# Two-block transformer step: where one contraction tile stands beside the first gated unit of a layer

### Which function is being tuned?

```python
def gla_chunk_scan(q, k, v, log_g, state0, with_output):
    ...
    def step(state, inp):
        qc, kc, vc, gc = inp
        b = jnp.cumsum(gc.astype(jnp.float32), axis=2)
        b_last = b[:, :, -1:, :]
        new_state = (jnp.exp(b_last[:, :, 0, :])[..., None] * state
                     + jnp.einsum('bhsk,bhsv->bhkv', kc * jnp.exp(b_last - b), vc))
        ...
        diff = jnp.where(lower_tri, b[:, :, :, None, :] - b[:, :, None, :, :], -jnp.inf)
        a = jnp.einsum('bhtk,bhsk,bhtsk->bhts', qc, kc, jnp.exp(diff))
        o = (jnp.einsum('bhts,bhsv->bhtv', a, vc)
             + jnp.einsum('bhtk,bhkv->bhtv', qc * jnp.exp(b), state))
        return new_state, o

def gla_bidir(q, k, v, lr, g, q_c, k_c, v_c, lr_c, g_c, w_gate, b_gate, norm_g, ctx_out):
    ...
    for d in range(2):
        gate_x = heads(jax.nn.log_sigmoid(lr[..., sl] @ w_gate[d] + b_gate[d]) / GLA_NORMALIZER, GLA_HEADS)
        ...
        o_x, _ = gla_chunk_scan(flip(q), flip(k), flip(v), flip(gate_x), s_c, True)
        outs_x.append(flip(o_x))
    y_x = gla_output(outs_x[0] + outs_x[1], g, norm_g)

def layer(x, ctx, ...):
    (xc_in, xc_b, xc_c, xq, xk, xv, xgq, xgk, xgv, xgg, xlr) = jnp.split(hx @ w_in, COL_SPLITS, axis=-1)
    ...
```

### What was edited?

One tile of those in front of the first unit goes into the unit: the first unit takes two tiles between its levels, as the others do. The own pairs now stand between the two output-gate tiles. ScalarE makes the first unit's factors before the output gates' tiles are copied out, VectorE clears the states and the score matrices and makes the first queries before it uses the own pairs' product, and the wait for the tiles' slots in front of that is gone. ScalarE copies out the first of the two tiles at the sixth level of the first unit.

```diff
--- before.py
+++ after.py
@@ -2443,14 +2443,14 @@
             pe.wait_ge(lr_ready, tally.next("lr_ready"))
             pe_gate(pe, tally, 0)
             pe_x_tiles(pe, tally, 2, True)
-            pe_x_tiles(pe, tally, 2, with_ctx)
+            pe_x_tiles(pe, tally, 1, with_ctx)
             for t in range(2):
                 pe_own_pairs(pe, tally, t, toks)
             pe_x_tiles(pe, tally, 1, with_ctx)
             before = None
             for i in range(4):
                 U = gated_unit(i, toks)
-                kinds = (with_ctx or i == 3,) * (1 if i == 0 else 2)
+                kinds = (with_ctx or i == 3,) * 2
                 if i < 3:
                     pe_gate(pe, tally, GATED_ORDER[i + 1])
                 for pos in range(len(LEVELS)):
@@ -2506,6 +2506,8 @@
             soft(0, tally.take("misc_done"), tally.read("misc_done"))
             for t in range(2):
                 act_proj(act, tally, gk[:, t, :], NT)
+            act_gated_factors(act, tally, gated_unit(0, toks))
+            act_gated_other(act, tally, gated_unit(0, toks))
             if layer == 0:
                 act.wait_ge(final_ready, tally.next("final_ready", KC))
                 act.dma_start(h2_kept[:, :, 0:toks], H[:, :, 0:toks]).then_inc(h2_stored, 16)
@@ -2513,8 +2515,6 @@
                 act_proj(act, tally, gg[:, t, 0:toks], toks, ACT.Silu)
             act.preload_act_table_set(LOG_EXP)
             tally.passed("misc_done", 2)
-            act_gated_factors(act, tally, gated_unit(0, toks))
-            act_gated_other(act, tally, gated_unit(0, toks))
             act.wait_ge(h2_stored, 16 * (layer + 1))
 
             def side_tile(i):
@@ -2531,8 +2531,8 @@
                         act_gated_turn(act, tally)
                     if pos == 0 and i < 3:
                         soft(i + 1, *gate)
-                    if pos == 1:
-                        side_tile(max(2 * i - 1, 0))
+                    if pos == 1 and i:
+                        side_tile(2 * i - 1)
                     if pos == 2 and i:
                         act_gated_states(act, tally)
                     if pos == 4 and i:
@@ -2540,7 +2540,7 @@
                     if pos == 4 and i < 3:
                         act_gated_factors(act, tally, after)
                         act_gated_other(act, tally, after)
-                    if pos == 5 and i:
+                    if pos == 5:
                         side_tile(2 * i)
                     if pos == 4:
                         last_masked = misc_free[ms], read
@@ -2607,6 +2607,12 @@
             for t in range(2):
                 dve.tensor_tensor(own[:, t, 0:toks], gq[:, t, 0:toks], gk[:, t, 0:toks], ALU.mult).then_inc(own_ready, 1)
             tally.passed("own_ready", 2)
+            dve.memset(gS[:, :, :], 0.0).then_inc(s_clear, 1)
+            dve.wait_ge(s_clear, tally.next("s_clear"))
+            for i in range(2):
+                dve.memset(gated_unit(i, toks)["P"], 0.0).then_inc(p_clear, 1)
+            dve.wait_ge(p_clear, tally.next("p_clear", 2))
+            dve_gated_queries(dve, tally, gated_unit(0, toks))
             for t in range(2):
                 ms = tally.take("misc_done")
                 dve.wait_ge(misc_done, tally.now("misc_done"))
@@ -2614,14 +2620,6 @@
                                          in1=oacc2[:, t, 0:toks], op0=ALU.mult, op1=ALU.mult).then_inc(misc_free[ms], 1)
                 dve.wait_ge(misc_free[ms], tally.read("misc_done"))
             skip_tiles(tally, 2)
-            for back in (1, 2):
-                dve.wait_ge(slot_free[tally.place("group", back)], tally.read("group", back))
-            dve.memset(gS[:, :, :], 0.0).then_inc(s_clear, 1)
-            dve.wait_ge(s_clear, tally.next("s_clear"))
-            for i in range(2):
-                dve.memset(gated_unit(i, toks)["P"], 0.0).then_inc(p_clear, 1)
-            dve.wait_ge(p_clear, tally.next("p_clear", 2))
-            dve_gated_queries(dve, tally, gated_unit(0, toks))
 
             def sum_values(U):
                 dve_gated_sum(dve, tally, oacc2[:, U["t"], 0:toks], toks)
```

### Where does the old version spend its time?

How to read it: one execution, slowest core, us unless ns; L and a number is a source line. 1 busy time by engine, 2 the same in 40 slices (tenths; PEclk the granted TensorE clock), 3 DMA queues, 4 the chain that set the end, 5 groups by cost and what they waited for, 6 DMA issues and landing times.

```text
span 3380.4 us, 48858 instructions
## 1 busy us (share of the span) xinstructions
PE 3242.7 (96%) x18352; PEld 2834.3 (84%) x18352; DVE 1900.3 (56%) x2868; ACT 1112.1 (33%) x1515; POOL 168.7 (5%) x78
## 2 busy tenths in 40 slices
PE   6999999999999999999899999999999999999998
PEld 3899999888788878888678768999999777678887
DVE  7664442648867668884556574653433456743334
ACT  3421212345531233223433373211212333633222
POOL 7100000000000000000011100000000012000000
PEclk8999999999999999999999999999999989999999
DMA  7333331411132234552120102333321211122222
GB/s 263 131 130 119 124 131 61 145 64 43 38 107 78 96 130 174 187 199 101 64 81 32 61 23 75 124 127 122 137 88 69 89 44 51 45 75 100 98 91 97
DMA packets 102044, 339.09 MB, mean 100 GB/s; under 512 B 10407, under 2 KB 21543, under 8 KB 100488
## 3 DMA queue, kind: packets, MB, share of 16 engines
q1 hardware_dynamic: 83276, 300.96, 24.9%
q10 hardware_dynamic: 18620, 36.11, 3.1%
HBM read 322.88 MB, written 14.16 MB: 100 GB/s over the span
## 4 chain that ended last, share of the span: by engine, by line
PE 83%; DVE 10%; ACT 3%; issue 2%; POOL 1%; DMA 1%; ACTq 0%; DVEq 0%; POOLq 0%; SPq 0%
PE ps L454 64%; PE ps L500 6%; PE ps L1181 2%; PE ps L484 2%; PE ps L2209 1%; PE ps L2792 1%; PE ps L1124 1%; PE ps L2818 1%; PE ps L2841 1%; PE ps L2196 1%; DVE gP L1497 1%; POOL ed L1772 1%; DVE wr_lo L561 1%; POOL folded L1779 1%; ACT wr_hi L551 1%
## 5 line engine op out<-in xcount | busy, mean ns | idle before, releaser
L551 ACT ACTIVATE wr_hi<-raw 128x1024 fp32r<-128x1024 f32 x388 | 411.8, 1061 | 572.5 <-PE ps L454 515.4
L561 DVE TENSOR_TENSOR wr_lo<-raw,wr_hi 128x1024 fp32r<-128x1024 f32 x348 | 426.2, 1225 | 87.6 <-ACT wr_hi L551 56.6
L979 DVE TENSOR_TENSOR ff_raw<-ps,ff_gate 128x768 f32<-128x768 f32 (+1 forms) x88 | 72.6, 825 | 576.2 <-PE ps L454 572.3
L454 PE MATMUL ps<-xx_hi,wr_hi 128*128 128x512 f32 x976 | 385.5, 395 | 1.8 <-ACT ff_gate L928 1.7
L454 PE MATMUL ps<-xx_lo,wr_hi 128*128 128x512 f32 x976 | 382.6, 392 | 0.0
L454 PE MATMUL ps<-xx_hi,wr_lo 128*128 128x512 f32 x976 | 382.5, 392 | 0.0
L454 PE MATMUL ps<-xa_hi,wr_hi 128*128 128x384 f32 x1344 | 341.0, 334 | 0.4 <-ACT ff_gate L928 0.4
L454 PE MATMUL ps<-xa_hi,wr_lo 128*128 128x384 f32 x1344 | 341.0, 334 | 0.0
L454 PE MATMUL ps<-xa_lo,wr_hi 128*128 128x384 f32 x1344 | 341.0, 334 | 0.0
L609 DVE CUSTOM_DVE_ANT_0 ps<-raw,cb 128x1024 f32<-128x1024 f32 x240 | 295.4, 1231 | 50.9 <-DMA raw<-in_mod_stream 34.3
L454 PE MATMUL ps<-hid_hi,wr_hi 128*128 128x384 f32 (+1 forms) x1056 | 316.1, 353 | 3.9 <-DVE H L1043 2.2
(11 more groups left out here) (440 smaller groups left out, 5241.9 us busy)
## 6 DMA issues: line engine op xcount, KB each, us to landing
raw<-in_stream SPq DMA_DIRECT2D x392, 512.0 KB, 3.5
raw<-in_mod_stream SPq DMA_DIRECT2D x160, 512.0 KB, 4.6
hyena_k<-fst ACTq DMA_DIRECT2D x18, 256.0 KB, 4.4
hK<-hyena_k ACTq DMA_DIRECT2D x4, 1152.0 KB, 6.6
h_kept<-H ACTq DMA_DIRECT2D x2, 2048.0 KB, 9.3
cb<-in_cb ACTq DMA_DIRECT2D x3, 1024.0 KB, 7.7
H<-in_h ACTq DMA_DIRECT2D x1, 3072.0 KB, 12.6
h_kept<-H ACTq DMA_DIRECT2D x1, 3072.0 KB, 11.5
```

The source lines that it names most:

```text
L454: last = pe.matmul(gslot(slot)[:, col:col + n], w, rhs[part], start=(bi == 0 and pi == 0), stop=(bi == len(blocks) - 1 and pi == 2))
L551: act.activation(wr_hi[:, s, :], raw[:, s % RAW, :], ACT.Copy).then_inc(tile_hi, 1)
L561: dve.tensor_tensor(wr_lo[:, s, :], raw[:, s % RAW, :], wr_hi[:, s, :], ALU.subtract).then_inc(tile_lo, 1)
L979: dve.tensor_tensor(parts(ff_raw[:, q, :], with_ctx), gparts(slot, with_ctx), parts(ff_gate[:, q, :], with_ctx), ALU.mult).then_inc(slot_f ...
```

### How long did it take before?

| | before |
|---|---|
| runs (median, lowest to highest) | 3382.49 us (3375.12 to 3390.81) |
| profiled execution, its own time | 3382.27 us |
| profiled execution, span | 3380.4 us |
| TensorE busy | 3242.7 us (96%) |
| VectorE, ScalarE, GpSimd busy | 1900.3, 1112.1, 168.7 us |
| mean granted TensorE clock | 0.978 |
| chain that ended last, by engine | PE 83%, DVE 10%, ACT 3% |

### What happened to the run time?

New time over old: 0.9944, so faster.

The changed kernel took 3365.0 us, the median of 7 runs (3357.93 to 3367.58), against 3382.49 us (median of 7, 3375.01 to 3390.81): 17.5 us less by the medians, and an estimated ratio of 0.9944 with a 95% interval of 0.9928 to 0.9961, 13 to 24 us faster.

What follows compares the result with a forecast made beforehand. TensorE was taken to bound the kernel except in the first gated unit of each second-block layer. At most 27 us of idle time and lost clock, less 3 and 2, gave 22 us back: 3360 us, range 3353 to 3377.

Steps and rivals of the forecast that it cites:

- the clock falls where the first unit's waits are: First gated unit, second-block layers: TensorE waits for VectorE's factor products between levels; granted clock halves for part of it.
- the fall reaches into the second unit: Second units: half clock lasts into them though TensorE is busy, reading 0.86 and 0.87 against 1.00 in third units.
- the preparation has to come early: First unit's preparation: done earlier on ScalarE and VectorE under remaining TensorE tiles; own pairs' products cause no wait.
- The sum of 22 us: First and second units, both layers: at most 27 us on the path, less 3 and 2, so 22 us back.
- 3 + 2 us for gaps that stay: Idle time kept: some 3 us as in the third units, another 2 us for VectorE's load in layer 1.
- the lost clock: Tile plus first unit, then second unit: 4.4 and 5.7 us in layer 0, 7.9 and 4.0 us in layer 1.
- the 5.7 us booked for that unit: Second unit of layer 0: lost clock of 0.14 x 40.90 = 5.7 us, counted as on the path.
- Some more waiting in layer 1: Layer 1: VectorE's 22 us against some 20 us of TensorE work leaves more waiting; 2 us subtracted.
- The strongest other way: Denser first unit still at half clock: moved tiles 14 us dearer against 5 us idle saved, 3391 us; chance slower 0.08.

### Why was the prediction right?

The main cause: the moved tile fills the gaps in which TensorE waited for VectorE in the first gated unit of each layer, and so its granted clock no longer falls to half there. Before, the four stretches (tile with first unit, second unit, in two layers) lost (1 - clock) x length = 4.4 + 5.7 + 7.9 + 4.0 = 22.0 us to the lower clock and 7.9 us to idle time; after, 0.05 x 37.2 = 1.9 us, in the second unit of layer 0, and 4.8 us. Of the 22.3 us by which these stretches became shorter, TensorE's busy time gave 19.2 us, for all but the same products, and its idle time 3.1 us. The number that shows the cause is not one of the change: with the tile left in front and the first unit's own tile simply computed a second time, 13.8 us more work, the kernel took 3375.97 against 3381.3 us, faster by a ratio of 0.998 (0.9967 to 0.9993), with the clock at 1.00 in all four stretches.

What the fall is, the windows of layer 0 in the kernel before show, over the end of the first unit and the beginning of the second (from 1767.6 us on):

```profile
1752.00:1757.00 5.00, 3.33 (x36) 2.54 (x34) 4.66 (x13) 1.05 (x2) 0.00 (x0) 1.00 0.01 3
1757.00:1762.00 5.00, 5.00 (x42) 4.30 (x44) 2.96 (x4) 2.04 (x4) 0.00 (x0) 0.65 0.00 0
1762.00:1767.50 5.50, 5.50 (x28) 4.53 (x26) 1.03 (x2) 0.80 (x1) 0.00 (x0) 0.50 0.00 0
1767.50:1772.00 4.50, 4.50 (x21) 2.74 (x20) 1.02 (x1) 0.00 (x0) 0.00 (x0) 0.50 0.00 0
1772.00:1777.00 5.00, 5.00 (x30) 4.47 (x28) 2.92 (x3) 0.00 (x0) 0.00 (x0) 0.65 0.00 0
```

The first number behind the length is TensorE's busy time, the third from the end the granted clock. TensorE is idle for 1.67 us of the first row and busy without a break in the others, and it runs at half clock for most of those.

One thing stays open. The useless tile closes the gaps and also raises the share of large products among the unit's small ones, so this run doesn't say which of the two holds the clock up. That a wait can bring it down by itself is seen with the tile moved and the preparation left late: the unit had the products of the changed kernel, TensorE waited once for 4.9 us, and the clock read 0.50 behind it.

Point by point:

- That the clock falls where the first unit's waits are, and that the fall reaches into the second unit: right, as the rows above show. The Trainium skill bears on it in "TensorE: Matmul & The Clock Gate", section "Part 1: The HAM clock gate": the gate sets TensorE's clock by how busy it has lately been, at one of two levels, 1.2 or 2.4 GHz. The rows agree as to the levels: half clock reads 0.50, full clock 1.00, and a window that holds both reads between them.
- That the preparation has to come early, off TensorE's path: right, and as a sum of parts it would have been wrong. The early preparation (factors, clears and first queries) with the tile back in front took 3382.08 us, and the tile moved without the preparation 3380.02 us, neither to be told from the 3381.3 us of the kernel before.
- The sum of 22 us (5.5 us of idle time and 22 us of lost clock in these stretches, less 3 + 2 us for gaps that stay): the windows gave 22.3 us, the medians 17.5 us (13 to 24). That the windows agree so closely is in part luck. Of the idle time in tile and first unit 2.4 us stayed and not 5, while of the lost clock, which the sum took to come back whole, 1.9 us stayed and busy time fell by 19.2 us.
- The term mis-sized is the lost clock, priced from one execution. Over the timed runs the mean granted clock was 0.9771 (25 runs before) and 0.9819 (7 runs changed), which over 3380 us is an estimate of 16 us; the two profiled executions, with 0.978 and 0.984, show some 20 us, since the changed kernel's was the fastest of its seven. And with the early preparation alone, whose waits in the first unit are those of the kernel before to the tenth, the second unit of layer 0 took 35.9 us at full clock against 39.4 us by the same marks, so that most of the 5.7 us booked for that unit need not be lost in an execution. In which stretches the other timed runs had their lower clock, no run shows.
- Some more waiting in layer 1, 2 us of the sum, since VectorE's 22 us stood against some 20 us of TensorE work: wrong, at a small price. The 22 us were those of tile and unit together; in the changed unit VectorE was busy 18.25 us and TensorE 21.47, and TensorE's idle time was 1.3 us, no more than the 1.4 us of the third unit before.
- The strongest other way, that the denser unit is let down to half clock all the same and takes the tile's work with it: it did not happen; the first units read 1.00 in both layers.

### What carries over to other kernels?

Where TensorE alternates with another engine, read the granted clock stretch by stretch and price the gaps by what the clock does behind them: here 8 us of idle time stood beside 22 us lost to half clock, part of it in stretches with 1.0 and 1.5 us of gaps. Price it from more than one execution. Work that has to be done anyway belongs into such gaps, but it leaves the place where it covered something else, here the preparation of the unit; that must find another cover in the same change, or the wait moves and the clock falls there, as it did here behind the 4.9 us. Two parts, neither of which shows a gain alone (3382.08 and 3380.02 us against 3381.3), can make one together, so a part measured alone says little about what it is worth beside the other.

### What did the runs show of the hardware?

How much time at half clock an execution has is not fixed by the program: in 25 runs of the kernel before, the mean granted clock went from 0.982 down to 0.971, and the time with it, from 3374.69 us (0.981) to 3398.14 us (0.971). The kernels whose clock falls in the first units spread most, 23.5 us (before, 25 runs), 15.4 (early preparation alone, 10 runs, clock 0.982 to 0.973) and 15.7 (tile alone, 10 runs, 0.983 to 0.976); the two whose first units stay at full clock spread 6.5 (tile computed twice, 10 runs) and 9.7 us (changed, 7 runs). That the fall in these units makes the wider spread is argued from the five ranges. It does not make all of it: the profiled execution of the tile alone came 9.5 us late to the first stretch that its edit touches.

Of what waiting is left in the first unit of layer 0, the changed kernel's timeline shows the reason: an elementwise product on VectorE that ran beside one on GpSimd.

```profile
1750.49 2.38 POOL L3142 TENSOR_TENSOR wr_lo<-raw,wr_hi 128x1024 fp32r<-128x1024 f32 x1 [18.65 <-ACT wr_hi L551]
...
1750.67 2.61 DVE L1482 TENSOR_TENSOR gK<-gK,gT 128x384 f32<-128x384 f32 x1 [1.72 <-PE ps L1181]
...
1753.20 0.54 DVE L1484 TENSOR_TENSOR gQ<-gQ,gT 128x384 f32<-128x384 f32 x1
...
1753.80 0.77 PE L1181 MATMUL ps<-gQ,gK 64*128 64x64 f32 x9 [0.93 <-DVE gQ L1484]
```

The product of 128x384 elements took 2.61 us, where it takes 0.56 us in the levels in which GpSimd is idle, and ended 0.4 us behind GpSimd's; TensorE then waited 0.93 us for the product behind it. The Trainium skill has a rule for it, in "SBUF — State Buffer", section "Who interferes with whom": a VectorE instruction with two SBUF inputs and a GpSimd instruction that reads SBUF exclude each other, and the later one waits. The rows agree with it, by some 2 us.

The same meeting stood behind the longest wait of the kernel before. In layer 1 the same product started at 2746.29 us beside a GpSimd product that ran from 2745.95 to 2748.31 us, took 2.42 us, and TensorE waited 2.4 of its 2.9 us there. No run keeps the two apart in the kernel before, so what that alone would give back is not shown.
